# The second layer's Hyena filter among the first layer's merge and gate-and-up products, with key sums in four column groups

## The edit

The second layer's filter tables are loaded from GpSimd's queue when the first layer's mix begins. The network's three products stand behind the three products of mix step 0, the taps behind the first two of step 3, the spectrum's first tile around the norm's rows ahead of gate-and-up, its other three tiles behind the first three gate-and-up chunks. The spectrum (10 rows of 256 per partition, 1.3 MB) is written to HBM and read back by the second layer's table loads. The key sums go to four groups of 32 output rows, with a quarter of the tokens in each; the roots and reciprocals are taken of 256 columns instead of 1024, and eight products with a column of the identity spread them back. In the second layer the keys come after hy chunk 0 instead of 1.

```diff
 HY_ORDER = (2, 3, 4, 5, 0, 1)
-KEYS_AT = (0, 1)
+KEYS_AT = 0
+S_BANK = ((2, 2, 2, 7), (4, 6, 7, 6))
 MODS = 2 * MODC
...
         KRX = at("KRX", [P, 2, TX], 140 * K)
+        KR1, KIZ1 = at("KR1", [P, 2, 2, TX], 128 * K), at("KIZ1", [P, 2, 2, TX], 140 * K)
+        KRX1 = at("KRX1", [P, 2, TX], 198 * K)
         HHI, HLO = at("HHI", [P, HT, TB], 120 * K, F32R), at("HLO", [P, HT, TB], 132 * K, F32R)
         A = 144 * K
...
-        FW = [[at(f"FW{l}{i}", [FE if i == 0 else FH, FH], off + 256 * i) for i in range(3)] for l, off in enumerate((129 * K, 193 * K))]
-        FU = at("FU", [FH, 4, TX], A + 24 * K)
-        HA = at("HA", [FH, 3, TX], A + 28 * K)
+        FW4 = [at("FW40", [FH, 2 * HW], A + 36 * K), at("FW41", [FH, 2 * HW], 120 * K)]
+        DEC = [at("DEC0", [P, 2, HW], A + 32 * K), at("DEC1", [P, 2, HW], 124 * K)]
+        HF = [at("HF0", [P, 2, 2, HW], A + 40 * K), at("HF1", [P, 2, 2, HW], 132 * K)]
+        ZF = [at("ZF0", [FE, TX], A + 31 * K), at("ZF1", [FE, TX], 136 * K)]
+        FW = [[at(f"FW{l}{i}", [FE if i == 0 else FH, FH], off + 256 * i) for i in range(3)] for l, off in enumerate((129 * K, 137 * K))]
+        FU = [at("FU0", [FH, 4, TX], A + 24 * K), at("FU1", [FH, 4, TX], 132 * K)]
+        HA = [at("HA0", [FH, 3, TX], A + 28 * K), at("HA1", [FH, 3, TX], 128 * K)]
         HY = at("HY", [P, 12, TB], A + 24 * K)
         YS = at("YS", [P, 2, CTILES, TX], A + 32 * K)
...
+            if layer == 0:
+                eng.wait_ge(S("mod_used"), MODS)
+            else:
+                eng.wait_ge(S("pe_done"), FIRST["mix0"])
+            for dst, src in ((FW[layer][0][:, :], d["filt_w1_2"][layer]), (ZF[layer][:, :], d["zfeat"]),
+                             (FW[layer][1][:, :], d["filt_w2_2"][layer]), (FW[layer][2][:, :], d["filt_w3_2"][layer]),
+                             (FW4[layer][:, :], d["filt_w4_2"][layer]), (DEC[layer][:, :, :], d["decay"].rearrange("(t p) n -> p t n", p=P))):
+                eng.dma_start(dst, src).then_inc(S(("filter", "late")[layer]), 16)
+
+        def dft_table(eng, sem):
+
+            eng.dma_start(DFT[:, :, :, :], d["dft"].rearrange("r (t p) n -> p r t n", p=P)).then_inc(S(sem), 16)
         def load_rows(eng, name):
...
@@ -486,8 +492,11 @@
                     sp.wait_ge(S("xd"), 2 * KT)
                 sp.wait_ge(S("pe_done"), FIRST[f"qkv{layer}"])
                 if layer == 1:
-                    filter_tables(1)
-                    dft_table(1)
+                    dft_table(sp, "dft")
+                    sp.wait_ge(S("late"), 160)
+                    for dst, row, n in ((KR, 0, 4), (KIZ, 4, 4), (KRX, 8, 2)):
+                        flat = dst[:, :, :].rearrange("p a n -> p (a n)") if n == 2 else dst[:, :, :, :].rearrange("p a b n -> p (a b n)")
+                        sp.dma_start(flat, spectrum_rows[:, row:row + n, :].rearrange("p a n -> p (a n)")).then_inc(S("tables"), 16)
...
-                pool.wait_ge(S("tables"), 32 * (layer + 1))
+                pool.wait_ge(S("tables"), (32, 112)[layer])
...
                 if layer == 0:
+                    filter_tables(pool, 1)
+                    pool.wait_ge(S("f_dec"), 8)
+                    dft_table(pool, "late")
                     ctx_over_rms(1)
+                    pool.wait_ge(S("f_fix"), 4)
+                    for src, row, n in ((KR1, 0, 4), (KIZ1, 4, 4), (KRX1, 8, 2)):
+                        flat = src[:, :, :].rearrange("p a n -> p (a n)") if n == 2 else src[:, :, :, :].rearrange("p a b n -> p (a b n)")
+                        pool.dma_start(spectrum_rows[:, row:row + n, :].rearrange("p a n -> p (a n)"), flat).then_inc(S("late"), 16)
...
+            def spectrum_out(layer, ct):
+
+                act.wait_ge(S("s_ct"), 4 * layer + ct + 1)
+                src = PS[:, S_BANK[layer][ct], :].rearrange("p (h n) -> p h n", h=2)
+                kr, kiz, krx = ((KR, KIZ, KRX), (KR1, KIZ1, KRX1))[layer]
+                act.activation((kr if ct < 2 else kiz)[:, :, ct % 2, :], src, ACT.Copy).then_inc(S("s_ev"), 1)
                 if ct == 0:
-                    act.activation(KRX[:, :, :], src, ACT.Copy).then_inc(S("s_ev"), 1)
+                    act.activation(krx[:, :, :], src, ACT.Copy).then_inc(S("s_ev"), 1)
...
-                        spectrum_out(3)
-                    if layer == 1 and q < 3:
-                        filter_sine(1, q)
...
-
-                if layer == 1:
-                    act.wait_ge(S("f_k"), 1)
-                    for h in range(2):
-                        act.activation(KR[:, h, :, :], PS[:, 6:8, TX * h:TX * h + TX], ACT.Copy).then_inc(S("f_kc"), 1)
-                    act.activation(KRX[:, :, :], PS[:, 6, :].rearrange("p (h n) -> p h n", h=2), ACT.Copy).then_inc(S("f_kc"), 1)
...
-                    if q == KEYS_AT[layer]:
+                    if q == KEYS_AT:
                         act.wait_ge(S("h_ss"), 5 * layer + 1)
-                        act.activation(HSQ[:, :, :], PS[:, 6:8, :], ACT.Sqrt, scale=1.0 / DH2, bias=EPSC[:, 0:1])\
+                        act.activation(HSQ[:, 0, 0:TX], PS[:, 6, 0:TX], ACT.Sqrt, scale=1.0 / DH2, bias=EPSC[:, 0:1])\
                            .then_inc(S("h_std"), 1)
-                if layer == 1:
-                    query_pair(3)
-
                 tq = nt // P
                 act.wait_ge(S("h_ss"), 5 * layer + 5)
...
+                    if layer == 0 and m == 0:
+                        for l in range(3):
+                            filter_sine(1, l)
...
                     if i is None and j == FT - 1:
+                        act.wait_ge(S("late"), 160)
...
+                    if layer == 0 and i is None and j < 3:
+                        for ct in ((0, 1), (2,), (3,))[j]:
+                            spectrum_out(1, ct)
...
+            def nyquist(layer, krx, kiz):
+
+                dve.wait_ge(S("s_ev"), 5 * layer + 5)
+                dve.tensor_copy(krx[0:1, :, :], kiz[0:1, :, 0, :]).then_inc(S("f_fix"), 1)
+                dve.wait_ge(S("f_fix"), 2 * layer + 1)
+                dve.memset(kiz[0:1, :, 0, :], 0.0).then_inc(S("f_fix"), 1)
...
-                    if layer == 1 and q < 3:
-                        network(1, q)
-                    elif layer == 1 and q < 5:
-                        decay(1, q - 3)
...
+                def key_roots():
+
+                    dve.wait_ge(S("h_std"), 2 * layer + 1)
+                    dve.reciprocal(HSQ[:, 0, 0:TX], HSQ[:, 0, 0:TX]).then_inc(S("h_kr"), 1)
+
                 def keys():
-                    dve.wait_ge(S("h_std"), 2 * layer + 1)
+                    dve.wait_ge(S("h_krow"), layer + 1)
                     for kv in range(2):
-                        dve.reciprocal(HSQ[:, kv, :], HSQ[:, kv, :]).then_inc(S("h_kr"), 1)
-                    for kv in range(2):
-                        dve.wait_ge(S("h_kr"), 2 * layer + kv + 1)
                         dve.scalar_tensor_tensor(out=QKV[:, 8 + kv, :], in0=QKV[:, 8 + kv, :], scalar=par("k_norm_2", layer),
-                                                 in1=HSQ[:, kv, :], op0=ALU.mult, op1=ALU.mult).then_inc(S("h_kn"), 1)
+                                                 in1=PS[:, 6 + kv, :], op0=ALU.mult, op1=ALU.mult).then_inc(S("h_kn"), 1)
...
+                    if q == KEYS_AT + 1:
+                        key_roots()
                     split_w(None, c + AHEAD)
-                    if q == KEYS_AT[layer] + 1:
+                    if q == KEYS_AT + 1:
                         keys()
-                    if q >= KEYS_AT[layer] + 2:
-                        rotated(q - KEYS_AT[layer] - 2)
+                    if q >= KEYS_AT + 2:
+                        rotated(q - KEYS_AT - 2)
...
-                dve.wait_ge(S("f_fix"), 2 * layer + 2)
+                if layer == 0:
+                    dve.wait_ge(S("f_fix"), 2)
+                else:
+                    dve.wait_ge(S("tables"), 112)
...
+                    if layer == 0 and m == 0:
+                        network(1, 0)
+                    if layer == 0 and m == 3:
+                        decay(1, 0)
...
                         merged_lo(range(6))
+                        if layer == 0:
+                            decay(1, 1)
...
+                    if layer == 0 and m == 0:
+                        network(1, 1)
...
+                    if layer == 0 and m == 0:
+                        network(1, 2)
...
+                    if layer == 0 and i is None and j == 2:
+                        nyquist(1, KRX1, KIZ1)
...
             def network(layer, l):
                 if l == 0:
-                    pe.wait_ge(S("filter"), 96 * (layer + 1))
+                    pe.wait_ge(S(("filter", "late")[layer]), 96)
+                    if layer == 1:
+                        pe.wait_ge(S("oh_ev"), 2)
                 else:
...
                     pe.wait_ge(S("f_h"), 3 * layer + 3)
-                    if layer == 1:
-                        pe.wait_ge(S("n_std"), 11)
...
+            def later_spectrum(ct, parts):
+
```

(130 more changed lines are left out.)

12 lines of the change are left out of this document (1 added, 11 removed).

## What the kernel has to compute

```python
def hyena_filter(length, fw1, fb1, fw2, fb2, fw3, fb3, fw4, freq):
    ...
    h = jnp.sin(freq[0] * (z @ fw1 + fb1))
    h = jnp.sin(freq[1] * (h @ fw2 + fb2))
    h = jnp.sin(freq[2] * (h @ fw3 + fb3))
    h = (h @ fw4).reshape(length, 2, HYENA_WIDTH)
    ...
    h = h * decay[:, None, :]
    return h[:, 0], h[:, 1]

def bidirectional_long_conv(v, h_fwd, h_bwd):
    ...
    v_f = jnp.fft.rfft(v.astype(jnp.float32), n=n_fft, axis=1)
    k_f = jnp.fft.rfft(k, n=n_fft, axis=0)
    return jnp.fft.irfft(v_f * k_f[None], n=n_fft, axis=1)[:, :length]

def second_block(...):
    for layer in range(DEPTH_2):
        ...
        q = apply_rope(split_heads_norm(q, q_norm[layer], N_HEADS), cos, sin)
        k = apply_rope(split_heads_norm(k, k_norm[layer], N_KV_HEADS), cos, sin)
        attn = latent_attention(q, k, v, kc, vc)
        hyo = hyena_mix(hy, conv_w[layer], conv_b[layer], *filt, hyena_bias[layer])
        x_mix = merge_branches(attn, hyo, g, w_o_attn[layer], w_o_hyena[layer], w_out[layer])
        ...
        x = x + gate1 * x_mix
        x = x + gate2 * swiglu_2(modulate(rms_norm_2(x, norm_ffn[layer]), shift2, scale2),
                               w_gate_up[layer], w_down[layer])
```

## Where the time went without the edit

| | |
|---|---|
| median of three runs | 1981.83 us (1979.93 to 1982.67) |
| profiled execution | 1980.48 us, span 1978.7 us |
| granted TensorE clock, mean | 0.981 |
| TensorE (PE) busy | 1890.7 us, 96% |
| VectorE (DVE) busy | 971.7 us, 49% |
| ScalarE (ACT) busy | 753.6 us, 38% |
| GpSimd (POOL) busy | 113.6 us, 6% |
| mean DMA rate | 143 GB/s |

### Profiler output for the unedited kernel

One profiled execution on the slowest core, in us unless ns is written; L12 is line 12 of the kernel. 1 busy time (PEld: TensorE's weight loads), 2 busy tenths in 40 slices (PEclk: granted clock), 3 DMA queues, 4 the chain that ended last, 5 costly groups with the idle time before them and its releaser, 6 DMA issues.

```text
span 1978.7 us, 29207 instructions
## 1 busy us (share of the span) xinstructions
PE 1890.7 (96%) x12308; PEld 1640.9 (83%) x12308; DVE 971.7 (49%) x1145; ACT 753.6 (38%) x916; POOL 113.6 (6%) x106
## 2 busy tenths in 40 slices
PE   7999998999999999999999899999989989999998
PEld 6989895888997788767888788888867768989997
DVE  5545465564565427763324422223345585464454
ACT  5334434433435534254223422222234435453443
POOL 3000111200003201000000100000010010000000
PEclk8999999999999899999999999999989999999999
DMA  9996476699543322002233233323234212546641
GB/s 251 324 308 239 146 264 232 210 295 296 193 150 107 123 86 86 22 1 85 85 106 93 78 88 103 93 98 107 85 102 145 68 60 65 188 132 192 187 176 63
DMA packets 288472, 283.42 MB, mean 143 GB/s; under 512 B 8728, under 2 KB 265381, under 8 KB 282227
## 3 DMA queue, kind: packets, MB, share of 16 engines
q1 hardware_dynamic: 287024, 279.43, 44.7%
q0 software_dynamic: 1120, 2.46, 0.4%
q10 hardware_dynamic: 227, 0.06, 0.0%
HBM read 280.71 MB, written 1.07 MB: 142 GB/s over the span
## 4 chain that ended last, share of the span: by engine, by line
PE 85%; DVE 6%; ACT 4%; POOL 3%; issue 1%; DMA 0%; POOLq 0%; SPq 0%; DVEq 0%; ACTq 0%
PE PS L1591 25%; PE PS L1592 24%; PE PS L1593 24%; PE PS L1707 2%; PE PS L2141 1%; POOL SQ L562 1%; POOL X L578 1%; DVE WLO L1011 1%; PE PS L2103 1%; PE PS L2129 1%; ACT PB L919 1%; PE PS L1996 1%; PE PS L1733 1%; PE PS L2163 1%; ACT WHI L623 1%
## 5 line engine op out<-in xcount | busy, mean ns | idle before, releaser
L1591 PE MATMUL PS<-AHI,WHI 128*128 128x256 f32 (+1 forms) x2480 | 796.5, 321 | 16.7 <-DVE ALO L1312 6.5
L1592 PE MATMUL PS<-ALO,WHI 128*128 128x256 f32 (+1 forms) x2480 | 786.2, 317 | 0.0
L1593 PE MATMUL PS<-AHI,WLO 128*128 128x256 f32 (+1 forms) x2480 | 785.5, 317 | 0.0
L1011 DVE TENSOR_TENSOR WLO<-RAW,WHI 128x2048 fp32r<-128x2048 f32 x210 | 485.0, 2311 | 431.2 <-ACT WHI L623 431.1
L1591 PEld LDWEIGHTS PS<-AHI,WHI 128*128 128x128 f32 x2480 | 478.6, 193 | 78.1 <-issue 26.2
L623 ACT ACTIVATE WHI<-RAW 128x2048 fp32r<-128x2048 f32 x210 | 400.5, 1908 | 279.1 <-PE PS L1593 258.7
L1592 PEld LDWEIGHTS PS<-ALO,WHI 128*128 128x128 f32 x2480 | 479.0, 193 | 29.8 <-issue 1.2
L1593 PEld LDWEIGHTS PS<-AHI,WLO 128*128 128x128 f32 x2480 | 478.8, 193 | 29.0
L1591 PE MATMUL PS<-SHI,WHI 128*128 128x256 f32 (+1 forms) x704 | 219.7, 312 | 0.0
L1592 PE MATMUL PS<-SLO,WHI 128*128 128x256 f32 (+1 forms) x704 | 217.9, 310 | 0.0
L1593 PE MATMUL PS<-SHI,WLO 128*128 128x256 f32 (+1 forms) x704 | 217.9, 309 | 0.0
(11 more groups left out here) (258 smaller groups left out, 1654.1 us busy)
## 6 DMA issues: line engine op xcount, KB each, us to landing
RAW<-in_w_in_dram SPq DMA_DIRECT2D x98, 512.0 KB, 4.4
MRAW<-in_w_mod_dram SPq DMA_DIRECT2D x48, 1024.0 KB, 6.2
RAW<-in_ffn_w_gu_dram SPq DMA_DIRECT2D x88, 512.0 KB, 7.5
RAW<-in_w_gate_up_dram SPq DMA_DIRECT2D x88, 512.0 KB, 4.9
RAW<-in_ffn_w_down_dram SPq DMA_DIRECT2D x44, 512.0 KB, 4.3
RAW<-in_w_down_dram SPq DMA_DIRECT2D x44, 512.0 KB, 4.2
RAW<-in_w_out_dram SPq DMA_DIRECT2D x24, 512.0 KB, 4.5
RAW<-in_w_o_attn_dram SPq DMA_DIRECT2D x16, 512.0 KB, 4.3
```

The costliest lines, as they stand in the source:

```text
L1011: dve.tensor_tensor(WLO[:, c % RING, :], RAW[:, c % RING, :], WHI[:, c % RING, :].bitcast(F32), ALU.subtract)\
L1591: pe.matmul(out, whi, xhi, start=first, stop=False, skip_group_check=shared)
L1592: pe.matmul(out, whi, xlo, start=False, stop=False, skip_group_check=shared)
L1593: return pe.matmul(out, wlo, xhi, start=False, stop=last, skip_group_check=shared)
```

## A guess before measuring

TensorE, busy for 96% of the span, was taken as the bound. Gains of 8.1 us less costs of 5.8 gave 2.3 us, plus about 1 us of clock: 1978.5 us, range 1970 to 1987.

## Measured

New time over old: 0.997, so close to no change.

The changed kernel takes 1973.54 us (median of six runs, 1971.81 to 1977.18), the kernel before 1981.05 us (1978.63 to 1983.45). The ratio is 0.997, with a 95% interval of 0.9959 to 0.998: 5.9 us faster, between 4 and 8 (the medians by themselves differ by 7.5 us). Ratios are of fast runs alone: one launch of a later variant, at 2665.9 us with a granted clock of 0.651, is left out of them. The profiled execution took 1973.66 us, its span is 1971.8 us.

A forecast was written before the change was run, and what follows sets the result against it.

The forecast's parts named there:

- The filter is moved, not removed.: Second layer's filter: its 14.1 us of spectrum and 4.0 us of taps on TensorE are now paid in the first layer.
- One spectrum tile hides in the first layer's second norm.: First layer's second norm, 5.5 us of idle TensorE: a tile of 3.5 us placed there should hide about 3.2 us.
- the clock's term: First layer's second norm, granted clock 0.91: filling its gap should keep the clock up, for about 1 us.
- The second layer's keys free VectorE, 4 us of waits net.: Second layer: earlier keys and less VectorE work remove waits of 3.0 and 2.8 us; part returns at forward transforms, 4 us net.
- The sine's wait of 0.9 us goes.: Filter taps: their wait of 0.9 us for the sine should go.
- New idle time of 4.6 us in the first merge step.: First merge step: the network's second product waits for ScalarE's sigmoid, weight copy, table load and sine, 4.6 us of new idle time.
- Key sums cheaper, spreading adds, 0.6 us more per layer.: Key sums, each layer: 1.9 us falls to about 0.6, spreading reciprocals costs 1.9 again; 0.6 us more, 1.2 in all.
- The way to the other side, late tables or late weights.: Tables landing after the first merge product, or extra reads delaying second-layer weights: TensorE idles 8 us more, 1987 us; slower 0.22.

## Looking back

### Why the prediction of 1978.5 us was near, and where it fell short

The prediction gave 1978.5 us, a small gain, with 1970 to 1987 as range; the kernel takes 1973.54 us, a ratio of 0.997 (0.9959 to 0.998). The time is in the range, and the gain, 5.9 us by the ratio and 7.5 by the medians, is about twice the 3.3 us that was summed. The main cause is that TensorE waits less and runs less at half clock: over the span it was idle for 82.6 us where it was idle for 88.0, and 53.9 us of its products ran at half clock where 62.2 did, which together is worth 5.4 + 4.2 us against about 2.6 us of added work. Two parts of the change bring this in shares of like size: with the filter moved and the old keys kept the kernel took 1977.31 us (0.9989 of the kernel before), with the new key sums alone 1978.68 us (0.9988). The filter's move would bring far more but for one wait that it adds: with that wait taken away the kernel took 1966.37 us (0.9936).

- **The filter is moved, not removed.** Right. Its spectrum was 14.1 us of TensorE and is 14.7, its taps 4.0 and 4.0; the first layer's mix and gate-and-up grew by 13.5 and 8.9 us, the second layer's qkv and hy stages shrank by 17.2 and 13.9.
- **One spectrum tile hides in the first layer's second norm.** The prediction counted 3.2 us of hidden work and about 1 us of clock. Idle time fell by 3.4 us; the clock there went from 0.91 over 40 us to 1.00, which is 6.8 us at half speed less; about 5 us of them lay under products and cost 2.5 us, so the clock's term was sized too small. With the tile put behind the first gate-and-up products instead the kernel took 1977.87 us, and out with gate-and-up 5.7 us longer. The Trainium skill, "TensorE: Matmul & The Clock Gate", section "Part 1: The HAM clock gate", says that TensorE has two clock states, 1.2 and 2.4 GHz, and that activity keeps it in the faster; the traces agree: the norm ran at half clock for a while in the three kernels without the tile there, and at full clock in all with it.
- **The second layer's keys free VectorE, 4 us of waits net.** The waits in hy and attention that the change touches were 3.0 + 2.8 + 2.8 + 1.0 = 9.6 us and are 3.3 + 2.3 = 5.6 us: 4.0 us, as summed. What failed is that no clock was counted: before, three stretches at half speed lay in that part, 10.2 us together, and one of 3.4 us afterwards, so about 3.4 us more were gained. The reasons also had the wrong weight. The prediction put the earlier place of the keys first; the length of the chain from the squares over sums, roots and reciprocals to the keys counts more. New sums in the old place took 105.6 us in that part, old sums in the new place 110.7, both old 111.6, both new 104.6. One reciprocal of 1.7 us stands where two of 3.3 us held VectorE; how much of the gain is theirs and how much is the shorter sums and roots was not taken apart. Over the whole kernel the new sums are worth less, 2.8 us in the old place and 3.4 in the new by the ratios. The filter's work leaving VectorE had a share of its own: with the filter moved and the old sums kept, idle TensorE in that part was 12.9 us for 14.1.
- **The sine's wait of 0.9 us goes.** Right, and another wait of 1.8 us among the second layer's qkv chunks went with it, which the sum had left out.
- **New idle time of 4.6 us in the first merge step.** Right to a tenth: 4.6 us of TensorE waiting for ScalarE's sigmoid, weight copy of 1.90 us, table load of 1.28 us and sine of 0.42 us. Its price was sized too small, since half clock followed (0.83 over 20 us); with the first sine ahead of the second sigmoid the mix stage was 6.8 us shorter. The Trainium skill, "ScalarE: Activation LUTs", section "Table sets: the hidden batching unit", asks for activations to be batched by table set; here the sine sits between two sigmoids, and its load of 1.28 us is over a quarter of the wait.
- **Key sums cheaper, spreading adds, 0.6 us more per layer.** Right: 0.6 + 1.9 us for 1.9 in the second layer. In the first layer hy and attention took 171.0 us for 171.6, which hides it: before, that part had 3.4 us at half clock (granted clock 0.99 for 1.00). In the kernel with the filter moved, the keys early and the old sums the clock was 1.00 too and it took 170.2 us, so the new sums cost 0.8 us there. The Trainium skill, "TensorE: Matmul & The Clock Gate", section "Part 3: Packing small matmuls", states that matmuls on separate column tiles run at once; the trace agrees: sixteen instructions of 279 ns in four column groups took 0.6 us together, where the sixteen full-width spreading ones of 275 ns took 1.9.
- **The way to the other side, late tables or late weights.** It didn't happen. GpSimd issued the network's tables from 917.6 us, and the first network product ran at 928.4 us with no wait in front. The second layer's weights were not waited for with 1.3 MB more to read: its qkv stage has 0.2 us of idle TensorE in 47 us.

The sum that was made, 2.3 us and about 1 us of clock, stands against 7 us between the two traces: the missing part is 3.4 us of clock in the second layer's hy stage, about 1.5 us of clock at the norm and 1.8 us of an uncounted wait, less 2.2 us of clock behind the new wait. What is left, under 1 us, is of the size by which stages with no edit differ between traces: the first layer's down stage took 132.4 to 134.8 us in the eight kernels. That the sum came within 5 us is in part luck: the clock was left out where it was lost (2.2 us behind the new wait) as well as where it was gained.

Not settled: what makes the clock fall in the second layer's hy stage. The lower clock goes with the old key sums in every trace (10.2 us of it before, 13.6 in both moved-filter kernels with old sums, 3.4 to 6.8 in those with new ones). Each of its stretches begins inside a wait of TensorE or at most 2.2 us behind one, of 1.1 to 3.0 us: before, at 1577.4 us behind the query squares' wait (1573.4 to 1576.2) and at 1608.1 in the last rotation's (1605.5 to 1608.6). That speaks for the waits; but in the changed kernel waits of 1.9 and 2.0 us have no such stretch behind them, and wait and full-width sums weren't taken apart by a run.

### What to carry to other kernels

With TensorE busy for 96% of the span, moving small work paid where it filled a gap, such as the one at a norm's statistics, or took a wait away. Two gaps here were worth more than their length, since the clock went with them: 4.6 us of waiting opened cost 6.8, and 3.4 us filled at the norm gave about 2.5 more. Before a product that needs another engine is placed, read what that engine has in its queue between the trigger and the answer; here one line moved on ScalarE was worth as much as the whole change. And a row of statistics that is the same in all partitions needn't be inverted in all of them at full length: fold it over the partitions, invert it once, and let TensorE spread it.

### What the runs showed of the hardware that was not expected

- Half clock came without a long wait: the kernel before has no single wait of TensorE over 3.0 us from 1560 us to the end of attention, and yet 10.2 us at half speed there, in three stretches that begin in or just behind waits of 2.8, 1.6 and 3.0 us.
- Full-precision reciprocals on VectorE cost 3.3 us for 512 columns and 1.7 us for 256, 6 to 7 ns per column, where a multiplication of 512 columns (the keys by their norm weights) takes 0.69 us.
